# Query units dealt out between the key and value units, with six raw slots and three pairs of split buffers

## The edit

`HL` goes from 4 to 3 and `R` from 4 to 6; a pair takes 8 KB of a partition and a slot 4 KB, so that the memory is the same. `AHEAD` becomes 2. The order from unit 22 on deals the 32 query units between the 22 wide units of blocks 2 to 6 (one or two behind each), and the pieces of `w_ada` are dealt by each unit's share of matmuls (`unit_cost`: 8, 4 or 1) over all units. The sums of a section from the fifth on stand directly before the unit whose weights follow its last piece. Query blocks get other banks (two of `misc_bank`), and the squares, roots and turns of the norms other steps.

```diff
-FINISHED = ((0, 1, 2, FQ_FIRST, FQ_FIRST + 1, 3, 4, 5, 6, B_Q, B_Q + 1))
+OWN = (FQ_FIRST, FQ_FIRST + 1, B_Q, B_Q + 1)
...
-    for b in FINISHED:
-        out += [(b, u) for u in units_of(b)] + ([Z] if b == 0 else [])
+    out += [(0, u) for u in units_of(0)] + [Z] + [(1, u) for u in units_of(1)]
+    rest = [(b, u) for b in range(B_FV, B_Q) for u in units_of(b)]
+    own = [(b, u) for b in OWN for u in range(8)]
+    for i, unit in enumerate(rest):
+        out += [unit] + own[i * len(own) // len(rest):(i + 1) * len(own) // len(rest)]
     return out
...
+def unit_cost(unit):
+
+    return 8 if unit == Z else 1 if unit[0] >= B_Q else 4
...
-R = 4
-HL = 4
+R = 6
+HL = 3
 AHEAD = HL - 1
...
-    wide = [n for n in range(SECOND, UNIT[B_Q, 0] - 2) if n == UNIT_Z or ORDER[n][0] < B_Q]
+    cost = list(itertools.accumulate(unit_cost(unit) for unit in ORDER[SECOND:]))
+    pieces = len(left) + len(cost)
     given = 0
     for n in range(SECOND, UNIT_END):
-        if n in wide:
-            due = len(left) * (wide.index(n) + 1) // len(wide)
+        if n < UNIT_CMP:
+            due = min(max(pieces * cost[n - SECOND] // cost[-1] - (n - SECOND + 1), given), len(left))
...
-        out.setdefault(next(x for kind, x in STREAM[i:] if kind == "w") - AHEAD + 1, []).append(q)
+        x = next(x for kind, x in STREAM[i:] if kind == "w")
+        out.setdefault(x - AHEAD + 1 if q <= ADA1 else x, []).append(q)
...
-    return {B_Q: s.gb[0], B_Q + 1: s.gb[1], FQ_FIRST: s.mb[3], FQ_FIRST + 1: s.gb[3]}[b]
+    return s.mb[3 if b in (FQ_FIRST, B_Q) else 0]
...
     if b >= B_Q:
-        pe.wait_ge(*{B_Q: (s.bank_free[0], B_Q), B_Q + 1: (s.bank_free[1], B_Q), FQ_FIRST: (s.gates_ready, 1),
-                     FQ_FIRST + 1: (s.bank_free[3], B_FV + 1)}[b])
+        if b == FQ_FIRST + 1:
+            pe.wait_ge(s.key_read, 8)
+        elif b >= B_Q and b != FQ_FIRST:
+            pe.wait_ge(s.q_copied, 1 + b - B_Q)
...
-            split_hi(nc, act, s, 2)
             for n in range(UNIT_CMP):
```

More of the change, by code:

```diff
@@ L1 @@
+import itertools
 from collections import namedtuple
@@ L404, in vector_stream @@
             accumulate(nc, dve, s, x)
-            if x >= PER * (ADA1 + 1) and x % PER == 8:
+            if x >= PER * (ADA1 + 1) and x % PER == 12:
                 late_section(nc, dve, s, x // PER - 1)
@@ L465, in await_start @@
         pe.wait_ge(s.bank_free[m], b)
-        if b == B_FV + 1 and m == 3:
-            pe.wait_ge(s.q_copied, 2)
 def project_unit(nc, pe, s, b, u):
@@ L514, in result_of @@
     return [(slice(0, 512), s.kcvT[:, m, 0:T])]
-NORM = {0: (0, 16), 1: (1, 16), FQ_FIRST: (2, 4), FQ_FIRST + 1: (3, 4), B_SLC: (4, 8), B_WIN: (5, 8), B_Q: (6, 4), B_Q + 1: (7, 4)}
+HEADS = {0: 16, 1: 16, B_SLC: 8, B_WIN: 8, B_Q: 4, B_Q + 1: 4, FQ_FIRST: 4, FQ_FIRST + 1: 4}
+NORM = {b: (i, HEADS[b]) for i, b in enumerate(sorted(HEADS, key=lambda b: UNIT[b, 7]))}
+KEYS_TURNED = ((0, 6, 0), (0, 7, 2), (1, 9, 4), (1, 10, 6))
 SQUARES_BEFORE = {b: sum(c for i, c in NORM.values() if i < NORM[b][0]) for b in NORM}
@@ L565, in phase_front @@
         cyclic = sem("cmp_cyclic")
-        turned, turned_read = sem("fk_turned"), sem("fk_turned_read")
+        turned, s.key_read = sem("fk_turned"), sem("fk_turned_read")
         zs, za, gtr, decay_in, aux_set = (sem("z_vector"), sem("z_scalar"), sem("gates_turned"), sem("decay_in"),
@@ L671, in read_key @@
                 nc.scalar.activation(s.fkT[:, t, :], s.mb[t % 2][:, :], ACT.Copy,
-                                     scale=s.cols[:, 1, V_FOX_K:V_FOX_K + 1]).then_inc(turned_read, 1)
+scale=s.cols[:, 1, V_FOX_K:V_FOX_K + 1]).then_inc(s.key_read, 1)
             act.wait_ge(cols_done, 1)
@@ L714, in _ @@
                 if past in NORM:
-                    squares(past, 0, NORM[past][1] if past >= B_Q else NORM[past][1] // 2)
+                    squares(past, 0, 8 if past < 2 else NORM[past][1])
                 past = ended(n, 2)
-                if past in NORM and past < B_Q:
-                    squares(past, NORM[past][1] // 2, NORM[past][1])
+                if past in (0, 1):
+                    squares(past, 8, 16)
                 past = ended(n, 3)
@@ L721, in _ @@
                     roots(past)
[L722 to L726, removed]
+                for b, back, t in KEYS_TURNED:
+                    if ended(n, back) == b:
+                        read_key(t)
+                        read_key(t + 1)
                 if n == UNIT_Z + 2:
@@ L760, in turn_key @@
                 if t >= 2:
-                    pe.wait_ge(turned_read, t - 1)
+                    pe.wait_ge(s.key_read, t - 1)
+                if t == 5:
+                    pe.wait_ge(s.gates_ready, 1)
                 if t == 0:
@@ L798, in _ @@
                     project_unit(nc, pe, s, *ORDER[n])
[L799 to L803, removed]
+                for b, back, t in KEYS_TURNED:
+                    if n > SECOND and ended(n, back) == b:
+                        turn_key(t)
+                        turn_key(t + 1)
                 if n == UNIT_Z + 8:
                     pe.wait_ge(zs, 5)
-                    nc.tensor.transpose(s.mb[3][:, 0:NZ], z_gate, s.ident[0:NZ, 0:NZ]).then_inc(gtr, 1)
+                    pe.wait_ge(s.key_read, 4)
+                    nc.tensor.transpose(s.mb[1][:, 0:NZ], z_gate, s.ident[0:NZ, 0:NZ]).then_inc(gtr, 1)
             section_sums(nc, pe, s, POOL_ADA)
@@ L980, in _ @@
                     dve.wait_ge(gtr, 1)
-                    nc.vector.tensor_copy(s.gates[:, :], s.mb[3][:, 0:NZ]).then_inc(s.gates_ready, 1)
+                    nc.vector.tensor_copy(s.gates[:, :], s.mb[1][:, 0:NZ]).then_inc(s.gates_ready, 1)
                 if n == UNIT[3, 6]:
```

## What the kernel has to compute

```python
mod = silu(c) @ w_ada + b_ada                       # six vectors of 2048
h = modulate(rms_norm(x), shift1, scale1)
fq, fk, fv, fz, nq, kc, vc, ksl, vsl, kw, vw, gz = split(h @ w_in)
o = concat(fox_attention(...), nsa_attention(...))  # eight heads each
x = x + gate1 * (o @ w_out)
h = modulate(rms_norm(x, norm2_g), shift2, scale2)
x = x + gate2 * (square(relu(h @ w_up)) @ w_down)
```

## Baseline

| what | us |
| --- | --- |
| median of three runs | 1051.0 (1045.1 to 1060.55) |
| profiled execution | 1050.99 |
| its span, core 1 (the slowest) | 1049.2 |
| spans of the other cores | 1025.9 to 1049.1 |
| PE busy, core 1 | 919.4 (88%) |
| DVE busy | 767.9 (73%) |
| ACT busy | 526.7 (50%) |
| DMA: 272.98 MB, mean | 260 GB/s |

### Its profile

One profiled execution on the slowest core, in us unless ns is written; L12 is line 12 of the kernel. 1 busy time (PEld: TensorE's weight loads), 2 busy tenths in 40 slices (PEclk: granted clock), 3 DMA queues, 4 the chain that ended last, 5 costly groups with the idle time before them and its releaser, 6 DMA issues. The chain is left out here.

```text
span 1049.2 us, 11307 instructions; the slowest of 8 cores (1025.9 to 1049.2 us)
## 1 busy us (share of the span) xinstructions
PE 919.4 (88%) x4084; PEld 740.0 (71%) x4084; DVE 767.9 (73%) x859; ACT 526.7 (50%) x769; POOL 122.5 (12%) x79
## 2 busy tenths in 40 slices
PE   0878999999898993997977878789799999999997
PEld 0867888888786873876756655567678888887665
DVE  2667577576768466767468876768789999988777
ACT  4332433421423352112265546666778888877664
POOL 0000000000000000000005922552101111110000
PEclk9996778789886885899999988999899999999999
DMA  9779697889988489899374554759979999999996
GB/s 285 261 213 309 205 312 253 252 265 281 281 255 238 128 241 284 271 272 274 121 228 148 181 181 164 238 172 322 328 241 326 330 340 321 348 324 335 335 329 218
DMA packets 75175, 272.98 MB, mean 260 GB/s; under 512 B 8390, under 2 KB 9033, under 8 KB 74608
## 3 DMA queue, kind: packets, MB, share of 16 engines
q1 hardware_dynamic: 75024, 272.15, 81.2%
q0 software_dynamic: 96, 0.12, 0.0%
HBM read 271.59 MB, written 0.52 MB: 259 GB/s over the span
## 5 line engine op out<-in xcount | busy, mean ns | idle before, releaser
L329 ACT ACTIVATE w_hi<-w_raw 128x1024 fp32r<-128x1024 f32 x152 | 159.4, 1058 | 283.8 <-DMA w_raw<-in_weights 245.8
L335 DVE TENSOR_TENSOR w_lo<-w_raw,w_hi 128x1024 fp32r<-128x1024 f32 x152 | 196.1, 1304 | 116.2 <-ACT w_hi L329 115.2
L335 DVE TENSOR_TENSOR w_lo<-keys_values,w_hi 128x1024 fp32r<-128x1024 f32 x170 | 212.5, 1275 | 35.3 <-ACT w_hi L329 32.6
L439 PE MATMUL product_bank<-w_hi,act_hi 128*128 128x512 f32 x432 | 190.5, 441 | 24.3 <-DVE w_lo L335 10.5
L329 ACT ACTIVATE w_hi<-keys_values 128x1024 fp32r<-128x1024 f32 x170 | 179.3, 1060 | 52.1 <-PE product_bank L441 25.8
L440 PE MATMUL product_bank<-w_lo,act_hi 128*128 128x512 f32 x432 | 186.9, 433 | 0.0
L441 PE MATMUL product_bank<-w_hi,act_lo 128*128 128x512 f32 x432 | 186.7, 432 | 0.0
L363 DVE SCALAR_TENSOR_TENSOR ada_acc<-w_raw,c_col,ada_acc 128x1024 f32<-128x1024 f32 x123 | 157.5, 1281 | 27.9 <-DMA w_raw<-in_ada 23.6
L439 PE MATMUL product_bank<-w_hi,o_hi 128*128 128x512 f32 x320 | 129.3, 404 | 6.7 <-DVE w_lo L335 2.7
L439 PEld LDWEIGHTS product_bank<-w_hi,act_hi 128*128 128x128 f32 x432 | 93.8, 217 | 51.0 <-DVE w_lo L335 15.0
L441 PE MATMUL product_bank<-w_hi,o_lo 128*128 128x512 f32 x320 | 125.1, 391 | 0.0
(11 more groups left out here) (255 smaller groups left out, 1180.9 us busy)
## 6 DMA issues: line engine op xcount, KB each, us to landing
keys_values<-in_weights SPq DMA_DIRECT2D x170, 512.0 KB, 14.7
w_raw<-in_weights SPq DMA_DIRECT2D x152, 512.0 KB, 5.8
w_raw<-in_ada SPq DMA_DIRECT2D x143, 512.0 KB, 5.9
front_work<-in_ada SPq DMA_DIRECT2D x13, 512.0 KB, 6.1
keys_values<-in_ada SPq DMA_DIRECT2D x13, 512.0 KB, 6.1
keys_values<-in_x SPq DMA_DIRECT2D x4, 1024.0 KB, 11.3
act_slots<-in_ada SPq DMA_DIRECT2D x7, 512.0 KB, 20.2
front_work<-in_weights SPq DMA_DIRECT2D x6, 512.0 KB, 7.3
```

What stands on the lines that cost most here:

```text
L329: nc.scalar.activation(s.w_hi[:, n % HL], s.slots[SLOT[i]], ACT.Copy).then_inc(s.w_hi_ready, 1)
L335: nc.vector.tensor_tensor(s.w_lo[:, n % HL], s.slots[SLOT[i]], s.w_hi[:, n % HL].bitcast(F32), ALU.subtract).then_inc(s.w_lo_ready, 1)
L439: nc.tensor.matmul(out, a_hi, b_hi, start=start, stop=False)
```

## Timing with the edit

The kernel now needs 5.0% less time.

The changed kernel takes 995.83 us (median of four runs, 992.17 to 999.79). Its ratio to the kernel before is 0.9502, with an interval from 0.9424 to 0.9581: 5% faster, twice the 2.5% that was forecast. On the 1051.0 us from which the forecast was made, that is 999 us (990 to 1007). The forecast of 1025 us was 29 us above the median measured, and 995.83 lies 5 us under the low end of its range.

The account below looks back on a forecast made before the run. From unit 22 to the front's end no engine was full; PE, DMA and DVE floors lay close, the MLP was DMA-bound. Mix -29, early -4, attention +2, projection +6, MLP +1, extra piece -1.6 gave 1025 us, range 1001 to 1047.

Parts of the forecast that it names:

- PE's waits: Unit 22 to the front's end: waits for sections 21.1 to about 1 us, banks 12.4 to 3, splits 8.
- The stage's 305 us: Unit 22 to the end of the front: 334 us less 29 from the even order of units and pieces.
- PE's floor at its mixed clock: Unit 22 to the front's end: 334 us less 41 of PE's waits leaves 293 us of PE work.
- PE's floor at 0.81: Unit 22 to the front's end: matmuls, section sums and turned keys take PE 296 us at clock 0.81.
- cost nothing by themselves: Six slots: same DMAs on the same queue; they let DMA's share rise from 0.79 to 0.90 in the stage.
- DMA's floor: Unit 22 to the front's end: 163 pieces, 85.5 MB, at 305 to 312 GB/s take 274 to 280 us.
- Early units: Before unit 22: a section PE waits 3.6 us for comes sooner, sums stand one unit later; -4 us.
- Output projection: Some 14 extra operations between splits, 9 us if all show on PE with three pairs; two in three taken, +6 us.
- DMA becomes the whole bound: Rival for the stage: PE's waits nearly vanish, DMA's 280 us remain; 1003 us in all, 991 at the extreme; chance 0.15.
- The coupling stays: Rival for the stage: engines still wait for each other, low clock throughout; stage 322 us, whole 1043; chance 0.22.
- three pairs bind the MLP: Rival for the MLP: everything between splits lengthens a pair's turn, 1.98 us a unit; whole 1103 us, slower; chance 0.06.
- Six slots don't raise the rate: Rival for the front: DMA keeps 2.05 us a piece, front gains nothing, tail costs 8; 1059 us; chance 0.05.

Follow-up runs that it names:

- e4: The changed kernel with the w_ada pieces dealt to the wide units and Z alone, as before the change; ratio to the kernel before 0.9473.
- e2: The changed kernel with four slots and four pairs again, so the new order, dealing and sums alone; ratio to the kernel before 0.9836.
- e3: The changed kernel with four slots in place of six, three pairs kept; ratio to the kernel before 0.9803.
- e8: The changed kernel with four slots and three pairs, without one of three products in the wide units from unit 22 on; 1024.47 us in one run.
- e6: The changed kernel with a seventh slot kept to the end of the front; ratio to the kernel before 0.9566.
- e7: The changed kernel, six slots, without the second of three products in the wide units from unit 22 on; 990.28 us in one run.
- e1: The kernel before with six slots and three pairs, its order of units and pieces left as it was; ratio to the kernel before 0.9632.
- e9: The changed kernel with two of the six slots made a fourth pair from the output projection on; ratio to the kernel before 0.9462.
- e10: The changed kernel once more, unedited, on the same chip as the fourth-pair run; ratio to the kernel before 0.9452.

## Review

### Why the prediction was right or wrong

**The direction and the place held.** The gain is in the stage from unit 22 on, and the tail hardly moves where the clock is the same. **PE's waits** came out nearly as written: sections 0 (forecast 1), banks 2.4 (3), splits 8.9 (8), 11.3 us in all (12).

**The step that failed is the floor under these waits.** The stage's 305 us stand on 293 us of PE work, "PE's floor at its mixed clock", with "PE's floor at 0.81", 296 us, as the check, since the earlier trace rows show that clock around the dense wide units. In the changed kernel the eight cores are granted 0.97 or 0.98 on average there, PE is busy for 262 us, and 262 + 11 = 273. The other floor of the prediction, 258 us at the full clock, was the one to add the waits to. The term was mis-sized by 305 - 274 = 31 us. That this is also the size of the whole miss is luck: the early units came out 7 us better than forecast, the MLP of the slowest core 10 us worse.

Core 2 of the kernel before could have told. Its waits in the stage are those of core 1:

```profile
PE misc_bank L427 <- DVE ada_acc L363: 21.9, 3, 16.5
PE product_bank L439 <- DVE keys_values L849: 12.7, 4, 4.8
PE product_bank L439 <- DVE w_lo L335: 8.7, 11, 1.3
```

But there PE is busy for 275 us and not for 293. So 17 of the 31 us are the choice of core 1, which had the low clock in this stage, and 13 are the step from 275 to 262, with the clock from 0.93 to 0.97. A part of these 13 lies where PE had run out of work, as core 2 before shows: 0.52 and 0.50 there, the lower of the clock's two levels (1.2 GHz). What the rest is was not worked out.

```profile
380.00:390.00 10.00, 0.00 (x0) 0.00 (x0) 7.82 (x7) 1.06 (x1) 0.00 (x0) 0.52 0.82 274
390.00:400.00 10.00, 8.03 (x27) 7.06 (x28) 6.34 (x7) 3.77 (x11) 0.00 (x0) 0.50 0.96 309
```

Where a core of the new order and six slots was granted 0.93 in the stage (e4, core 6), it took 288 us: a low clock does cost it, as the step said, but the change's execution had it elsewhere.

**The six slots were given no gain of their own in the stage.** The account above goes by PE's time; this one goes by what was changed. The prediction gave the order 29 us and wrote that six slots "cost nothing by themselves" and let the share rise. Measured by the medians of the table, the slots and pairs alone take the stage from 323 to 291 us (32), the order alone to 309 (14), and both to 273 (50). By the forecast's own measure, the stage by 163 pieces, its 305 us are 1.87 us a piece; four slots in the new order come near it, at 309 and 307 us (e2, e3), 1.90 and 1.88. That is a coincidence, as the 29 us were counted from core 1's clock: e2's core 3, at 0.84, took 320. What six slots add to the new order is the 34 us from 307 to 273. What was not worked out is the turn of a slot. Before, 5.3 us of transfer and 3.3 us of hold, by four slots, are 2.15 us a piece, and 161 pieces by that are 346 us: the stage, and the 20 to 25 us by which its first piece is issued ahead of it. The order only shortened the hold, to 2.7; then 8.1/4 = 2.02. Thinning PE (e8) shows that PE doesn't hold this stage with four, and the seventh slot (e6) that this limit ends at six.

**DMA's floor was too high as well.** It was put at 274 to 280 us, from 305 to 312 GB/s. The stage took 273, and e7 258 at a share of 0.98; 85.5 MB at the 331 GB/s of the MLP are 258 us.

**Early units: -4 us forecast (0 to -8), -11 measured.** Core 1 before and core 3 after come to unit 22 at 218.7 and 207.6 us. The clock explains little of that: from 120 us on both had 0.79 (the other row stands in the result), from 60 to 120 us 0.76 and 0.83. Core 1 before, with a wait that the changed kernel doesn't have, beside the 3.6 us of the earlier trace rows:

```profile
120.00:218.70 98.70, 98.70 (x383) 82.55 (x382) 68.02 (x66) 34.58 (x54) 0.00 (x0) 0.79 0.86 264
```

```profile
PE product_bank L439 <- ACT keys_values L643: 3.8, 1, 3.8
```

The pairs and the slots both have a part in it. On cores granted 0.79 or 0.80 from 120 us on, unit 22 begins at 216.7 to 219.0 us before, at 220.7 and 221.3 in e2 (four slots, four pairs), at 210.0 to 213.8 in e8 (four, three) and at 204.5 to 207.6 in the change. On cores at 0.96 or more it is 204.5 to 209.5 before, and 190.4 to 196.3 in e1 and e4; the low clock there cost this execution of the change some 14 us.

**The tail.** Attention: +2 forecast, 0 measured. Output projection: +6 (+1 to +9) forecast, +4.5 measured; e2, e3 and e9 show that it is the pair and not the slots. MLP: +1 forecast; at the full clock 296 in the change against 296.1 to 298.7, so none. Its first half does get slower (206 us for 128 units, 197 before) and the second faster (90 against 100): the lead is gone as forecast, and DMA hides it, at a share of 1.00 as in the earlier trace rows. Core 0 of the change, in a stretch as long:

```profile
708.00:957.00 249.00, 247.44 (x1068) 188.08 (x1067) 220.12 (x184) 190.73 (x199) 25.60 (x15) 1.00 1.00 330
```

On the slowest core the MLP took 11 us more, at a clock of 0.85 in its first half.

**The rivals.** The first, "DMA becomes the whole bound", came nearest with 1003 us and had a chance of 0.15; its stage of 280 us was 273. But PE is the bound beside DMA (e7). "The coupling stays" and "three pairs bind the MLP" didn't happen. (The second rival puts the tail at +8 and adds 6; with 8 it is 1045.) "Six slots don't raise the rate" is refuted by e1.

**What was to show it.** DMA at 0.88 to 0.95: it is 0.86 to 0.96. No stretch of 10 us under 0.3: one is left, 0.15 at 290 us. Sections near 0: yes. The stage at 305 us: no, 273.7. DMA in the MLP not under 0.97: 1.00 in the stretch above. Eight units of the MLP's first half at 12 us: 12.9.

**The clock.** The low clock moved: before, cores 0 and 1 had it in the front, and cores 4 and 5 up to unit 22 and in the MLP; in the change all eight have it from 120 to 207 us, and cores 2, 3, 6 and 7 again in the MLP. In e10, the same kernel, cores 4 and 5 alone have it in the MLP. The Trainium skill (TensorE: Matmul & The Clock Gate, "Seeing it yourself") tells of a limiter that takes a whole die to 13/16 of the clock. The early stretch of the change agrees with it, with 0.79 and 0.80 on core 3 and core 0; the MLP, with 0.85 on core 3 and 1.00 on core 0 of the same die, does not.

### What to carry to other kernels

Before an order of work gets the credit, work out the turn of a buffer from the issue, landing and release of some pieces: transfer time and hold, by the number of buffers, is the pace, as long as a free buffer is filled at once. The better order shortened only the hold here. The turn has to be taken anew for each number of buffers, as the transfer grows with it (5.3 us with four slots here, 6.7 with six). Two more buffers brought more here than a better order, up to the point where the next engine was full; past it one more only lengthened the waiting (the seventh slot: +0.5 us of transfer, +1.0 us of hold, 1 us of gain). Where the clock is granted unevenly, give a floor for either clock, and let the range span both.

### What was not expected of the hardware

With less work for PE its granted clock was lower, not higher: 0.82 on core 0 in e7's stage, where PE was busy for 232 of 258 us, against 0.97 in the change, where it was busy for 262 of 272. It was so on every core, in one execution of each: 0.79 to 0.88 in e7 against 0.97 or 0.98 in the change, and with four slots 0.78 to 0.87 in e8 against 0.94 to 0.96 in e3. The stage ended sooner all the same. What decides where and on which cores the clock falls stays open: two executions of one kernel (the change and e10) had it on different cores, and no run here was made to tell that apart.
